# Pool branch moved between the heads of an eight-core encoder layer, with its projection inside the last head

## The edit

The pool branch goes inside the heads. `u` is computed beside the values in heads 1 and 3, in four chunks each, from pooled chunks that are made there and stay on the chip; `mix` and its scaling come in heads 5 and 6; `a` takes the place of the gate and of `ck` between the scores of head 7. The gate of part 7 moves to head 6 and that of part 6 to head 5. The memory is loaded during head 6, squared ahead of the last exponentials, scaled behind them and transposed before the last `attend`. All `ck` jobs lie behind the heads, spread over the cross-attention. The heads are scaled by two VectorE operations instead of eight on ScalarE. The pools of slots open at other steps, and four raw slots are added for the time up to `ck`. A slot is now chosen by the step at which it comes free.

```diff
 for h in range(HEADS - 1):
     k_units(h + 1)
-    gate_units(h)
+    gate_units(HEADS - 1 if h == HEADS - 2 else h)
     if h % 2:
         v_units((h + 1) // 2)
+    if h in U_AT:                       # {1: 0, 3: 1}
+        wide(("u", U_AT[h]), "w_in", 0, U_AT[h] * HALF)
+    if h == MIX_AT:                     # 5
+        for i in range(2):
+            _units(("mix", i), "w_pool_group", i * HALF, 0, 4, 1)
+        gate_units(HEADS - 2)
-gate_units(HEADS - 1)
+for i in range(2):
+    wide(("a", i), "w_a_proj", 0, i * HALF)
...
-    (10, 4, FIRST["b", 0], FIRST["cv", 0] + 4, ("attend", HEADS - 1)),
-    (14, 4, FIRST["up", 0] + 2, END, ("cv", 1, 3)),
+    (10, 2, 0, FIRST["cv", 0] + 4, ("attend", HEADS - 1)),
+    (12, 2, 0, FIRST["cv", 0] + 4, ("a", 1, 3)),
+    (18, 4, 0, FIRST["ck", 0], ("k", HEADS - 1, 1, 1)),
+    (14, 4, FIRST["up", 0], END, ("cv", 1, 3)),
...
 # TensorE
-half("q", 0, (XOH, XOL), hi=2)
-pe.wait_ge(mem_scaled, 2)
-for i in range(4): transposes(("mem", i), ...)
...
 for h in range(HEADS - 1):
     scores(h, 0); k_part(h + 1, 0, 0); scores(h, 1); ...
     attend(h)
-    gate(h)
+    gate(HEADS - 1 if h == HEADS - 2 else h)
-    if h % 2:
+    if h in U_AT:
         for j in range(4):
             v_job((h + 1) // 2, j)
+            u_part(U_AT[h], j)
+    elif h == MIX_AT:
+        v_job((h + 1) // 2, 0)
+        for i in range(2): u_transposes(i)
+        for j in range(1, 4):
+            v_job((h + 1) // 2, j)
+            if j < 3: mix(j - 1)
+        for i in range(2): columns(("mixed", i), NAT[1][:], i)
+        gate(HEADS - 2)
 h = HEADS - 1
 scores(h, 0)
-gate(h)
+half("a", 0, AM, "mixed", hi=1)
 scores(h, 1)
-ck_job(0)
+half("a", 0, AM, "mixed", lo=1)
 for i in range(2): probs_transposes(h, i)
-ck_job(1, hi=1)
+pe.wait_ge(mem_scaled, 2)
+for i in range(4): transposes(("mem", i), ...)
 attend(h)
-ck_job(1, lo=1)
-u_job(0); heads transposes; u_job(1); u_transposes; b(0); mix; b(1) with mixed; two("a")
-ck_job(2) around merged; two("out"); ck_job(3) around h cross; two("cq")
+half("a", 1, AM, "mixed")
+ck_job(0, hi=1); heads transposes; ck_job(0, lo=1)
+b(0); b(1) with merged(0); two("out") with merged(1)
+ck_job(1) around h cross; two("cq"); ck_job(2) around cq cols
+cross_scores(0); ck_job(3); cv(0, 0); cross_scores(1); ...
...
 # VectorE, in front of the heads
-pool_group(0..5)        # 4 key tiles of a group each, stored to device memory
-rstd("mem", ("mem", 1), C_MEM, 2, D)
 # VectorE, in the heads
+pool_chunk(u, j)        # 2 key tiles of 2 groups, into PL
+pooled_low(u, j)
...
 # ScalarE, behind the heads
-for h in range(HEADS):
-    A(O[:, h, :], O[:, h, :], ACT.Copy, scale=SCL[:, h:h + 1]).then_inc(heads_scaled, 1)
 # VectorE
+for i in range(2):
+    V.tensor_tensor(O[:, hs, :], O[:, hs, :], SCL[:, hs]..., ALU.mult).then_inc(heads_scaled, 1)
```

More of the change, by code:

```diff
@@ L159, in _schedule @@
     ck_units(0)
+    for i in range(2):
+        wide(("b", i), "w_b_proj", 0, i * HALF)
+    _pair("out", "w_out")
     ck_units(1)
[L161 to L167, removed]
+    _pair("cq", "w_cq")
     ck_units(2)
-    _pair("out", "w_out")
     ck_units(3)
-    _pair("cq", "w_cq")
     for i in range(2):
@@ L291, in two @@
                 after[n]()
-    u_steps(0)
+    ck_steps(0, hi=1)
     for i in range(2):
         _transposes("heads", i)
-    u_steps(1)
-    _transposes("u cols", 0)
+    ck_steps(0, lo=1)
     _place(("b", 0))
[L299 to L304, removed]
-    _place(("b", 1))
[L306 to L311, removed]
-    _transposes("merged", 0)
[L313 to L319, removed]
+    linear("b", 0)
+    _place(("b", 1))
+    linear("b", 1, hi=3)
+    _transposes("merged", 0)
+    linear("b", 1, lo=3)
+    two("out", {3: lambda: _transposes("merged", 1)})
+    _transposes("h cross", 0)
+    ck_steps(1, hi=1)
+    _transposes("h cross", 1)
+    ck_steps(1, lo=1)
     two("cq")
     _transposes("cq cols", 0)
+    ck_steps(2, hi=1)
+    _transposes("cq cols", 1)
+    ck_steps(2, lo=1)
     def cv_part(i, lo, hi):
@@ L327, in cv_part, with scores_step @@
         linear("cv", i, lo=lo, hi=hi)
[L329 to L332, removed]
+    def scores_step(i):
         _place(("cross scores", i), 4 + i)
         _step("cross scores", i)
+    scores_step(0)
+    ck_steps(3)
+    cv_part(0, 0, 1)
+    scores_step(1)
+    cv_part(0, 1, 2)
+    _transposes("cross probs", 0)
+    cv_part(0, 2, 3)
+    _transposes("cross probs", 1)
+    cv_part(0, 3, 4)
     cv_part(1, 0, 1)
-    for i in range(2):
-        _transposes("cross probs", i)
-    cv_part(1, 1, 2)
     for i in range(2):
@@ L369, in _slots @@
     for u in range(len(UNITS)):
-        slots = [(used.get(slot, -1), slot, step) for count0, count, first, last, step in pools
+        slots = [(used.get((n, slot), -1), n, slot, step) for n, (count0, count, first, last, step) in enumerate(pools)
                  if first <= u < last for slot in range(count0, count0 + count)]
-        before, slot, step = min(slots, key=lambda s: s[:2])
+        before, n, slot, step = min(slots, key=lambda s: (free(s[0]) if s[0] >= 0 else DONE[s[3]] if s[3] else -1, s[2]))
         result.append((slot, before, DONE[step] if step else 0))
-        used[slot] = u
+        used[n, slot] = u
     return result
 END = len(UNITS)
-HIGH_ACT = FIRST["ck", 1]
+HIGH_ACT = FIRST["a", 1]
 HIGH_AHEAD = 2
@@ L397, with _split_at @@
 ]
-RAW_SLOTS = sum(p[1] for p in RAW_POOLS)
+RAW_SLOTS = 22
+def _split_at(u):
+    return FIRST_READ[max(u - 2, 0)]
 RAW = [(slot, ("unit", before) if before >= 0 else ("step", step) if step else None)
-       for slot, before, step in _slots(RAW_POOLS)]
+       for slot, before, step in _slots(RAW_POOLS, _split_at)]
 LOADS = [sum(RAW[v][0] == RAW[u][0] for v in range(u + 1)) for u in range(len(UNITS))]
-SPLIT = [(slot, LAST_READ[before] if before >= 0 else step) for slot, before, step in _slots(SPLIT_POOLS)]
+SPLIT = [(slot, LAST_READ[before] if before >= 0 else step) for slot, before, step in _slots(SPLIT_POOLS, LAST_READ.get)]
 def build(nc, t, out):
@@ L600, in build @@
         pooled = sem("pooled")
-        pooled_stored = [sem(f"pooled_stored_{i}") for i in range(2)]
-        pooled_loaded = sem("pooled_loaded")
         pooled_hi = sem("pooled_hi")
-        pooled_lo = [sem(f"pooled_lo_{g}") for g in range(GROUPS)]
+        pooled_lo = sem("pooled_lo")
         mem_scaled = sem("mem_scaled")
         scaled_t = sem("scaled_t")
-        merged = sem("merged")
         cross_neg = sem("cross_neg")
@@ L615, in build @@
         NORM = {n: i + 1 for i, n in enumerate(NORMS)}
-        SQUARES = ["own", "halo", ("mem", 0), ("mem", 1)] + [("head", h) for h in range(HEADS)]
+        SQUARES = ["own", "halo"] + [("head", h) for h in range(HEADS - 1)] + [("mem", 0), ("mem", 1), ("head", HEADS - 1)]
         SQUARES += [(n, i) for n in ("h1", "h2", "h3") for i in range(2)]
@@ L772, in mask_bias, with windows @@
                 nc.gpsimd.tensor_tensor(BT[:], BT[:], MASK[:], ALU.add).then_inc(bias_ready, 1)
[L774 to L779, removed]
+            def windows(i, j):
+                n = 4 * i + j
+                x = XR[:, 2 * j:2 * j + 2, :]
+                done = 2 * j if i == 0 else 8 + 4 * j
+                for g in range(2 * i + 2):
                     src, dst = (x, WA, WB, WA)[g], (WA, WB, WA, WB)[g]
@@ L782, in windows @@
                     width = XW - 2 * w + 1
[L783 to L787, removed]
+                    if g < 2 and n:
+                        pool.wait_ge(pooled, 2 * n - 1 + g)
+                    if done + g:
+                        pool.wait_ge(window, done + g)
                     nc.gpsimd.tensor_tensor(dst[:, :, 0:width], src[:, :, 0:width], src[:, :, w:w + width],
@@ L1019, in _ @@
             half("q", 0, (XOH, XOL), hi=2)
-            pe.wait_ge(mem_scaled, 2)
-            for i in range(4):
-                transposes(("mem", i), [MN[:, m, k * P:(k + 1) * P] for k in (2 * i, 2 * i + 1) for m in range(2)])
             half("q", 0, (XOH, XOL), lo=2)
@@ L1027, in _, with u_part, u_transposes, mix @@
             half("q", 1, (XOH, XOL), lo=1)
+            def u_part(i, j):
+                accs = [fill(what) if j == 0 else PS[BANK[what][0]] for what in (("u", i, "group", gl) for gl in range(2))]
+                pe.wait_ge(pooled_lo, 4 * i + j + 1)
+                wh, wl = unit(FIRST["u", i] + j)
+                n = j % 2
+                for gl in range(2):
+                    c = slice(gl * CDH, (gl + 1) * CDH)
+                    for k in range(2):
+                        ins = product(accs[gl][:, 0:CDH], PLH[:, n, gl, k, :], PLL[:, n, gl, k, :], wh[:, k, c],
+                                      wl[:, k, c], j + k == 0, j == 3 and k == 1)
+                ins.then_inc(tensor_done, 1)
+            def u_transposes(i):
+                for gl in range(2):
+                    wait_taken("u", i, "group", gl)
+                columns(("u cols", i), NAT[1][:], i)
+            def mix(i):
```

(158 more changed lines are left out.)

529 lines of the change are left out of this document (247 added, 282 removed).

## The computation

```python
xn = rmsnorm(h, norm_mix_g)
proj = xn @ w_in                      # u | q | k | v, 1024 columns each
# branch A: for group g: trailing mean of u over 2, 4, 8, 16 rows, minus u
y = einsum('bsgc,gcd->bsgd', pooled, w_group) * scale
y_a = y @ w_a_proj
# branch B: 8 heads, two softmax maps each, a = p0 - lam * p1, bias and chunk mask
y_b = (rmsnorm(a @ v, subln_g) * (1 - lambda_init)) @ w_b_proj
gates = sigmoid(xn @ w_gate + b_gate)
h = h + (g_a * y_a + g_b * y_b) @ w_out
h = h + cross_attention(rmsnorm(h), rmsnorm(mem), w_cq, w_ckv, w_co)   # 4 heads, 256 tokens
h = h + square(relu(rmsnorm(h) @ w_ff1)) @ w_ff2                       # hidden 4096
return rmsnorm(h, final_norm_g)
```

## Baseline

| | before |
|---|---|
| median of 3 runs (range) | 562.09 us (558.00 to 579.44) |
| profiled execution: own time / span of its slowest core | 557.23 / 555.4 us |
| spans of the eight cores | 539.9 to 555.4 us |
| granted clock of the eight cores | 0.969 to 0.981 |
| busy: TensorE, VectorE, ScalarE, GpSimd | 504.4, 373.3, 288.1, 116.4 us |
| read / written | 104.27 / 2.66 MB, 193 GB/s |

### Profiler output for the unedited kernel

The page is one execution under the profiler, slowest core; times in us unless marked ns, Lnnn a source line. Parts: engine busy times, 40 slices in busy tenths (PEclk is TensorE's granted clock), DMA queues, the critical chain, the costliest instruction groups (busy, mean ns, idle before and its releaser), DMA issues.

```text
span 555.4 us, 7264 instructions; the slowest of 8 cores (539.9 to 555.4 us)
## 1 busy us (share of the span) xinstructions
PE 504.4 (91%) x2802; PEld 430.8 (78%) x2802; DVE 373.3 (67%) x446; ACT 288.1 (52%) x437; POOL 116.4 (21%) x77
## 2 busy tenths in 40 slices
PE   1989977999999999999997869999898898998995
PEld 0678954889988998889986868788687676886884
DVE  0886998777057704572177767989774488976895
ACT  1863642333143212331243888756775569978682
POOL 0599676243023401431141000000000000000000
PEclk9979988999999999999998979999999999998998
DMA  7947184854032700471089989979994599999981
GB/s 187 299 101 208 63 239 135 208 125 142 1 84 75 222 1 15 138 182 46 1 154 323 255 240 283 296 269 274 291 323 171 153 327 322 322 275 318 294 332 44
DMA packets 65378, 107.40 MB, mean 193 GB/s; under 512 B 3336, under 2 KB 25096, under 8 KB 65088
## 3 DMA queue, kind: packets, MB, share of 16 engines
q1 hardware_dynamic: 65200, 106.86, 65.5%
q10 hardware_dynamic: 144, 0.09, 0.1%
HBM read 104.27 MB, written 2.66 MB: 193 GB/s over the span
## 4 chain that ended last, share of the span: by engine, by line
PE 54%; DVE 16%; DMA 14%; ACT 9%; issue 4%; POOL 2%; SPq 0%; DVEq 0%; ACTq 0%; POOLq 0%
PE bank L844 16%; PE bank L846 15%; PE bank L845 15%; DVE w_lo L1549 6%; ACT w_hi L1218 3%; DMA w_raw<-in_w_in 3%; DMA w_raw<-in_w_ckv 3%; DMA w_raw<-in_w_ff 3%; PE transpose_banks L869 3%; DMA w_raw<-in_w_co 3%; DMA x_t<-in_x_keys_t 2%; POOL w_hi L767 1%; PE score_banks L906 1%; PE score_banks L907 1%; PE bank L922 1%
## 5 line engine op out<-in xcount | busy, mean ns | idle before, releaser
L1549 DVE TENSOR_TENSOR w_lo<-w_raw,w_hi 128x1024 fp32r<-128x1024 f32 x170 | 212.4, 1287 | 38.9 <-ACT w_hi L1218 19.9
L1218 ACT ACTIVATE w_hi<-w_raw 128x1024 fp32r<-128x1024 f32 x128 | 130.2, 1054 | 37.1 <-DMA w_raw<-in_w_ff 12.6
L767 POOL TENSOR_SCALAR w_hi<-w_raw 128x1024 fp32r<-128x1024 f32 x42 | 55.2, 1323 | 102.5 <-PE bank L846 63.5
L844 PE MATMUL bank<-w_hi,x_t_hi 128*128 128x256 f32 x256 | 74.6, 292 | 0.9 <-DVE w_lo L1549 0.9
L845 PE MATMUL bank<-w_lo,x_t_hi 128*128 128x256 f32 x256 | 73.6, 288 | 0.0
L846 PE MATMUL bank<-w_hi,x_t_lo 128*128 128x256 f32 x256 | 73.6, 287 | 0.0
L1673 DVE CUSTOM_DVE_ANT_0 scores<-score_banks,bias_tile 128x1024 f32<-128x1024 f32 x16 | 19.6, 1224 | 69.0 <-PE score_banks L907 69.0
L844 PE MATMUL bank<-x_t_hi,w_hi 128*128 128x512 f32 x128 | 52.5, 410 | 0.4 <-DVE w_lo L1549 0.3
L844 PEld LDWEIGHTS bank<-w_hi,x_t_hi 128*128 128x128 f32 x256 | 50.4, 197 | 1.9 <-DVE w_lo L1549 1.5
L844 PE MATMUL bank<-w_hi,act_t_hi 128*128 128x512 f32 (+1 forms) x120 | 47.6, 397 | 4.5 <-DVE act_t_lo L1851 3.0
L846 PE MATMUL bank<-x_t_hi,w_lo 128*128 128x512 f32 x128 | 51.1, 400 | 0.0
(11 more groups left out here) (216 smaller groups left out, 1038.2 us busy)
## 6 DMA issues: line engine op xcount, KB each, us to landing
w_raw<-in_w_ff SPq DMA_DIRECT2D x64, 512.0 KB, 14.0
w_raw<-in_w_in SPq DMA_DIRECT2D x32, 512.0 KB, 9.8
w_raw<-in_w_gate SPq DMA_DIRECT2D x16, 512.0 KB, 9.3
w_raw<-in_w_ckv SPq DMA_DIRECT2D x16, 512.0 KB, 14.8
x_t<-in_x_keys_t SPq DMA_DIRECT2D x8, 512.0 KB, 11.3
bias_tile<-row_scratch SPq DMA_DIRECT2D x8, 512.0 KB, 6.5
w_raw<-in_w_b_proj SPq DMA_DIRECT2D x8, 512.0 KB, 10.0
w_raw<-in_w_a_proj SPq DMA_DIRECT2D x8, 512.0 KB, 12.2
```

The lines of the kernel that those rows point to most:

```text
L767: nc.gpsimd.tensor_scalar(WH[slot][:], WR[RAW[u][0]][:], 1.0, 1.0, ALU.mult, ALU.mult).then_inc(w_hi, 1)
L844: mm(acc, ah, bh, start=start, stop=False)
L1218: A(WH[slot][:], WR[RAW[high][0]][:], ACT.Copy).then_inc(w_hi_act, 1)
L1549: V.tensor_tensor(WL[slot][:], WR[RAW[split][0]][:], WH[slot][:].bitcast(F32), ALU.subtract).then_inc(w_lo, 1)
```

## On the chip

The edit cost 1.7% of the run time.

| | before | after |
|---|---|---|
| median (range) | 561.10 us (558.00 to 579.44, 4 runs) | 569.19 us (567.81 to 569.59, 4 runs) |
| ratio to before, 95% interval | | 1.0171 [1.013, 1.0213] |
| profiled execution: own time / span of its slowest core | 557.23 / 555.4 us | 567.81 / 566.0 us |
| spans of the eight cores | 539.9 to 555.4 us | 554.5 to 566.0 us |

The account below looks back on a forecast made before the run. The prediction took TensorE to bound the heads, and what feeds it (transfers, waits, VectorE) to bound the stretches behind and in front. 11 + 5 + 5 - 3 = 18 us off 562 gave 544 us, range 529 to 558.

Parts of the forecast that it names:

- 3 us for new waits in the heads: In the heads: 3 us set against the gains for new waits, as VectorE and ScalarE get more to do there.
- The way to the other side: Seven heads each lose 4 us to late VectorE or GpSimd results, tail gives 13: 577 us; slower by over 2%, 0.09.
- behind the heads, 8.6 us of idle and 5.2 of clock, of which I count 11: Behind the last head, 295 to 335 us: TensorE's idle time and lowered clock, together 13.8 us, 11 counted as gain.
- the 12.53 us transfer: Behind the last head: a 12.53 us wait for a piece of w_in that the pool branch needs.
- The part on conserved work: Heads and tail: no matrix work is taken away; the heads grow by the moved products and the tail shrinks by them.
- In front of the heads, 5 us: From 60 to 100 us: of 8.0 us TensorE idle, 5 counted as gain, as pooling sums and memory's norm leave.
- Further back, earlier weights may give 5: Further back in the kernel: weights that come earlier may give 5 us.

## Afterwards

### Why the prediction was wrong

**The main cause.** The kernel became 1.7% slower (561.1 to 569.2 us) because VectorE's in-order queue in the heads got pooling operations in front of the weight splits (the low parts `w_lo`) that TensorE needs next, and because the split of the last head's keys came behind a score. Between the first score and those of the last head, the eight cores' median grew from 201.9 to 234.3 us; 18.8 us of that are the products that were moved in, 13.6 us are new waits. With VectorE's order alone changed (splits first, pooling behind them), and no operation added or taken, the stretch took 222.1 us, and the kernel was level with the one before (ratio 0.997 [0.993, 1.001]). With GpSimd's window sums left out instead, the stretch stayed at 233.0 us.

**The step that failed first: "3 us for new waits in the heads".** No row stood behind this 3, and the stage was one where TensorE had been busy for 202.58 of 206.50 us, so that a late operand shows in full. It measured 13.6 us. The way to the other side that the prediction named had the right mechanism (a late VectorE or GpSimd result in in-order queues), but at 28 us for seven heads and with 0.09 as the chance of slower by over 2%. Six places made it: the keys of heads 2 and 4 (1.8 and 2.1 us, mean of the cores), the values and the first `u` product in head 1 (0.7 and 1.9), the values in head 3 (4.1) and head 7's keys (3.6), 14.2 us in sum where the kernel before lost 1.2, while smaller waits moved by some tenths. With VectorE's order alone changed these six fell to 0.1 us in sum, and about 2 us came back at other places. So the order made them; it stood in the changed kernel and could have been read there beforehand.

**The step that failed by as much: "behind the heads, 8.6 us of idle and 5.2 of clock, of which I count 11".** Nothing came of it. (The 5.2 us are high in themselves: they take the missing clock over all 40 us, idle time included, where the 31.4 busy us give 4.0.) The forecast took the 12.53 us transfer in the chain of waits for the cause. The transfer did leave, and 17.1 us of work left this stretch, but it shortened by only 16.1 us (154.3 to 138.2). In the kernel before, TensorE's longest wait behind the heads was not for that transfer's unit but for ScalarE's scaling of the heads (slowest core, 286 to 420 us):

```profile
PE bank L844 <- DVE w_lo L1549: 5.2, 4, 2.6
PE transpose_banks L869 <- ACT attn_out L1424: 3.8, 1, 3.8
```

Above their work, the steps of the heads' transposes lost 5.1 us, those of the pool branch's `u` and `mix` 3.1, and the first product of ck, the keys of the cross-attention, 4.6 (mean of the cores). The change did remove the first two. In their place the first ck product lost 6.4 us, the memory's transposes 2.1 and the units of `a` 2.6, with other waits further on. In front of that ck product TensorE now stands for 4.3 us, and the 5.2 us behind it ran at a mean granted clock of 0.56, so mostly at the lower of the two levels, 1.2 GHz. The windows of core 1 show both, the pause and what follows:

```profile
338.00:342.30 4.30, 0.00 (x0) 0.00 (x0) 4.27 (x9) 4.27 (x5) 0.00 (x0) 0.74 0.22 79
342.30:347.50 5.20, 5.17 (x26) 5.20 (x27) 2.16 (x2) 0.00 (x0) 0.00 (x0) 0.56 0.75 212
```

VectorE and ScalarE are busy through the whole pause, and the DMA engines for a share of 0.22. Leaving out the memory's norm left the pause at 4.34 us; letting GpSimd do four of ScalarE's roundings cut it to 2.77. So it is set by the last head's output, ScalarE's roundings, the splits and the memory's low parts, one behind the other on VectorE and ScalarE, and not by the norm or by a transfer. Which order of this chain would shorten it is open.

**"In front of the heads, 5 us": nearly right.** The stretch to the first score went from 88.2 to 83.2 us, but 1.8 of it are the memory's transposes, which came back later; 3.2 us are gained. (The pooling sums there, put at 0.7 to 0.9 us each, took up to 1.63 us; nothing hangs on it.)

**"Further back, earlier weights may give 5": wrong.** The MLP took 96.0 us before and 96.5 after, with 91.0 us of work (99.2 and 99.4 us on the slowest core of each). On the median core it runs at TensorE's pace of 1.36 us a unit in both, although its transfers fill most of the DMA time; earlier weights had next to nothing to give.

**The sum.** Forecast -18 us; measured, by stretches on the median core: -5.0 in front, +32.4 in the heads, -16.1 behind, +0.5 in the MLP, together +11.8. (The span of the slowest core grew by 10.6 us and the median time by 8.1.) Against the terms of the forecast the tail missed by 12.0 us, the waits in the heads by 10.6, the MLP by 5.5 and the front by 1.8. The part on conserved work was right; of the gained idle time only the first term came, and not all of it.

### What to carry to other kernels

When work moves into a stage whose main engine is already full, price the work, and then each operand that the engine waits for there: go through the helper's in-order queue instruction by instruction and see what now stands ahead of the next split. A helper that is busy for 63% of the stretch, as VectorE was here, can still be late each time. A pause that ends with a transfer in the chain need not be the transfer's; ask what would end it next if the transfer were early. Idle time is only gained when the whole chain behind it shortens. A test that changes nothing but the order of one queue tells order from load: here it took the waits at six places from 14.2 to 0.1 us.

### What the runs showed of the hardware that was not expected

While GpSimd worked, some VectorE operations with two inputs in SBUF took far longer than the same operations elsewhere in the trace: a w_lo split of 1.22 us took 2.60 beside the addition of the mask on GpSimd, and, with GpSimd's window sums left out, a pooling edge of 0.18 us took 1.03 beside a rounding of weights. Leaving those sums out hardly shortened the heads (234.3 to 233.0 us). In the places read, at the end of head 0 on cores 1 and 4, GpSimd's roundings then came earlier and fell on the same short operations of VectorE; that this is the whole reason is not shown.

A pause of 2.55 us on TensorE in front of head 7's keys was followed by 3.3 us at a granted clock of 0.50, and one of 4.3 us in front of the first ck product by 5.2 us at 0.56, so each of these waits cost more than its own length.
